# Products of a tile of ones ahead of the first sum of squares, and query tiles between the sums, in a hybrid decoder step

### What does this kernel compute?

```python
def rms_norm(x, w, eps=RMS_EPS):
    xf = x.astype(jnp.float32)
    y = xf * lax.rsqrt(jnp.mean(xf * xf, axis=-1, keepdims=True) + eps)
    return (y * w.astype(jnp.float32)).astype(x.dtype)
...
h = rms_norm(x, norm_mix[layer]) @ w_in[e]
qa, ka, va, qkv_b, z_b, beta_b, a_b = jnp.split(h, IN_SPLITS, axis=-1)
```

### Which lines change?

TensorE runs 26 products of the tile of ones with itself into a bank that nothing reads before it is written again, as soon as the tile is set. In the list of steps query tile 0 moves ahead of the sum of squares of chunk 1, and query tile 1 ahead of that of chunk 2, on every engine.

```diff
+WARM = 26
...
 def plan():
 
-    s = [("xsum", 0), ("xsum", 1), ("qa", 0), ("xsum", 2), ("qa", 1), ("qa", 2), ("qa", 3)]
+    s = [("xsum", 0), ("qa", 0), ("xsum", 1), ("qa", 1), ("xsum", 2), ("qa", 2), ("qa", 3)]
...
             pe.wait_ge(zeroed, 1)
+            for n in range(WARM):
+                pe.matmul(bank[:, 7, 0:P], ones[:, :], ones[:, :], start=True, stop=True)
             for st in STEPS:
```

### What did one profiled run look like?

How to read it: one execution, slowest core, us unless ns; L and a number is a source line. 1 busy time by engine, 2 the same in 40 slices (tenths; PEclk the granted TensorE clock), 3 DMA queues, 4 the chain that set the end, 5 groups by cost and what they waited for, 6 DMA issues and landing times. The chain is left out here.

```text
span 869.1 us, 14701 instructions; the slowest of 8 cores (864.6 to 869.1 us)
## 1 busy us (share of the span) xinstructions
PE 822.1 (95%) x6172; PEld 785.0 (90%) x6172; DVE 368.7 (42%) x847; ACT 273.4 (31%) x584; POOL 130.5 (15%) x155
## 2 busy tenths in 40 slices
PE   5899999999999999999999999999999788999994
PEld 3799999999998787888899899999999788999994
DVE  2815227386334685566543422221117963222101
ACT  4621212267623357454553320000011044200001
POOL 1043222214423000000000004400001900000000
PEclk9988999999999999999999999999999899999998
DMA  8813431622221300000201799844998502875502
GB/s 278 262 50 91 147 103 45 195 60 70 69 75 64 131 1 2 2 1 2 98 1 46 244 317 344 294 158 175 333 336 300 199 7 75 285 258 201 200 2 25
DMA packets 15601, 120.46 MB, mean 139 GB/s; under 512 B 1788, under 2 KB 4096, under 8 KB 8752
## 3 DMA queue, kind: packets, MB, share of 16 engines
q1 hardware_dynamic: 13856, 107.99, 36.9%
q0 software_dynamic: 1680, 11.54, 4.2%
HBM read 117.76 MB, written 2.67 MB: 139 GB/s over the span
## 5 line engine op out<-in xcount | busy, mean ns | idle before, releaser
L566 PE MATMUL bank<-xn_room,big 128*128 128x160 f32 (+1 forms) x912 | 118.2, 288 | 0.0
L566 PEld LDWEIGHTS bank<-xn_room,big 128*128 128x128 f32 x912 | 115.3, 191 | 0.0
L601 PE MATMUL bank<-gdn_room 128*128 128x128 f32 (+1 forms) x704 | 87.0, 273 | 4.0 <-DVE gdn_room L1421 3.9
L1639 POOL TENSOR_TENSOR wl<-ring,wh 128x1040 fp32r<-128x1040 f32 x25 | 66.6, 2683 | 154.9 <-ACT wh L894 154.9
L601 PEld LDWEIGHTS bank<-gdn_room 128*128 128x128 f32 (+1 forms) x704 | 80.4, 188 | 8.9 <-issue 8.2
L588 PE MATMUL bank<-xh,wl 128*128 128x384 f32 (+3 forms) x384 | 66.4, 317 | 4.2 <-DVE wl L1176 2.5
L588 PE MATMUL bank<-xh,wh 128*128 128x384 f32 (+3 forms) x384 | 68.9, 323 | 0.0
L1551 DVE TENSOR_TENSOR xn_room<-bank,xn_room 128x160 f32<-128x160 f32 (+1 forms) x44 | 13.6, 309 | 124.6 <-PE bank L566 113.3
L588 PE MATMUL bank<-xl,wh 128*128 128x384 f32 (+3 forms) x384 | 65.7, 315 | 0.0
L588 PEld LDWEIGHTS bank<-xh,wl 128*128 128x128 f32 x384 | 60.2, 197 | 4.8 <-DVE wl L1176 2.6
L588 PEld LDWEIGHTS bank<-xh,wh 128*128 128x128 f32 x384 | 60.4, 197 | 4.1 <-issue 3.5
(11 more groups left out here) (356 smaller groups left out, 1331.3 us busy)
## 6 DMA issues: line engine op xcount, KB each, us to landing
big<-in_w_gu SPq DMA_DIRECT2D x14, 2048.0 KB, 11.0
ring<-in_w_in SPq DMA_DIRECT2D x28, 520.0 KB, 4.7
big<-in_w_dn SPq DMA_DIRECT2D x8, 1408.0 KB, 7.1
gdn_room<-in_w_gu SPq DMA_DIRECT2D x4, 2048.0 KB, 17.0
ring<-in_w_gu SPq DMA_DIRECT2D x4, 2048.0 KB, 18.8
gdn_room<-in_w_dn SPq DMA_DIRECT2D x4, 1408.0 KB, 7.5
ring<-in_w_dn SPq DMA_DIRECT2D x4, 1408.0 KB, 7.1
ring<-in_w_out SPq DMA_DIRECT2D x2, 2048.0 KB, 14.0
```

What stands on the lines that cost most here:

```text
L566: mm = pe.matmul(out[0][:, u * E:u * E + E - c0], w[:, 2 * (j % 2) + u, k, :], xf[:, k, c0:E], start=(k == 0), stop=(k == KD - 1))
L601: mm = pe.matmul(out(b4(*job), h), lhs(h), rhs(h), start=True, stop=True)
L1639: pool.tensor_tensor(wl[:, s, :], w_raw[:, s, :], wh[:, s, :].bitcast(F32), ALU.subtract).then_inc(wl_done, 1)
```

### How long did it take before?

| | |
|---|---|
| time, median of 3 runs | 870.45 us (870.0 to 871.72) |
| the profiled execution's own time | 870.9 us |
| its span on the slowest core | 869.1 us (cores 864.6 to 869.1) |
| TensorE busy | 822.1 us, 95% of the span |
| VectorE, ScalarE, GpSimd busy | 368.7, 273.4, 130.5 us |
| mean granted TensorE clock by core | 0.973 to 0.978 |

### What was predicted before the run?

The prediction took a chain passing three times through TensorE, ScalarE and VectorE as the bound, with TensorE nearly always busy behind it. Loss of 4.5 us at full pace plus 3 for half pace, 7.5 in all, gave 878 us, range 872.5 to 883.

### Did it help?

Slower: a run takes 1.5% more time than it did.

The changed kernel takes 884.08 us (median of 4 runs, 883.48 to 884.53) against 870.49 us before: ratio 1.0154, 95% interval 1.0142 to 1.0166. It is 13.6 us slower. The profiled execution took 883.48 us, with a span of 881.7 us on its slowest core, core 2 (before: core 0, 869.1 us). TensorE is busy for 834.0 us instead of 822.1. The other engines do the same work in the same time to within 0.8 us.

The account below looks back on a forecast made before the run.

Parts of the forecast that it names:

- The order costs more than it gives: Query tiles 0 and 1 ahead of sums two and three: both sums wait for remainders, the third ending 38.7 instead of 32.2.
- The early products gain 2.6 us: First sum of squares: after 26 products it runs near full pace and ends near 12.2 instead of 14.8 us.
- 4.5 us of loss at full pace: Start of chunk 2 on VectorE: the later third sum delays it by 4.5 us, even with TensorE at full pace.
- Half pace at 3 us: Tile 0, rest of tile 1, third sum: low clock behind new waits adds up to 6 us, taken as 3.
- Two microseconds of slack ahead of chunk 2, and all of the rest reaches the end: VectorE free for chunk 2 about 2 us after its root could be ready; a later start reaches the end almost unshortened.
- The strongest way to the other side: Early products leave the clock high through 41 to 52 us, where half pace costs about 5 us, giving 868 us.

### Why the prediction had the direction right and the size too small

**Main cause.** The change makes the kernel 13.6 us slower because each query tile that was put between two sums of squares brought a wait of TensorE into the chain of sum, root, scaling and rounding that everything behind it hangs on, and because TensorE's clock fell to 1.2 GHz behind those waits and what followed ran at half pace. Scaling of chunk 2, which ends that chain, began 13.0 us later (48.7 instead of 35.7 us, median of the cores). With TensorE's waits filled with further products, chunk 2 began 5.9 us later than before and the kernel took 878.4 us, against 871.3 for the kernel before on that chip. So of the 13.0 us about 5.9 are the order itself and about 7.1 half pace, by the difference. The load of chunk 1 does not account for it, as its square began at 15.5 us in the changed kernel and at 15.4 with the waits filled (medians of the cores). Read row by row on the core that is slowest in the changed kernel, tile 0, the second sum, the rest of tile 1 and the third sum were together 8.0 us shorter with the waits filled.

**The order costs more than it gives: right.** The prediction said that tile 0 makes the second sum wait for the remainder of chunk 0, and tile 1 the third sum for a weight remainder that VectorE makes only after the second sum. Moved alone, tile 0 cost 6.2 us and tile 1 cost 7.8, 14.0 in sum; together they cost 13.6, so they nearly add up. The new order without the early products cost 14.8.

**The early products gain 2.6 us: this step failed too.** The prediction had the first sum at full pace and its end, with all that hangs on it, 2.6 us earlier. At full pace it was, 3.75 us on the slowest core instead of 6.60. But it ended only 1.3 us earlier (13.1 instead of 14.4 us, medians of the cores). The 26 products ran until 8.8 to 9.9 us, and on six of the eight cores the first sum followed them without a wait, 1.7 to 2.6 us after ScalarE had begun to square chunk 0, where the kernel before began it 1.2 us after; the products themselves held it up there. Of the 1.3 us the rounding of chunk 0 saw 0.5 (16.9 instead of 17.4), and with the products alone in the kernel the time was the same, ratio 1.000 (0.9991 to 1.001). On ScalarE the square of chunk 1 stands ahead of the rounding of chunk 0, and in the changed kernel it waited 1.1 to 2.0 us for the load of chunk 1. With the products alone, on one core half of chunk 0 was scaled at about 15.7 us (14.08 and half of 3.28), yet ScalarE stood idle until the load let the square begin at 16.96, and the rounding began at 18.35. The Trainium skill, page "TensorE: Matmul & The Clock Gate", section "Architectural detail: the array is 16× 32×32, not 1× 128×128", says that ScalarE's queue is strict first in, first out. This trace agrees, as the rounding, ready at 15.7 us, began 2.6 us later, behind the square that was not ready. The prediction went by the durations behind the first sum and did not ask whether the load was in.

**4.5 us of loss at full pace: nearly right.** With TensorE's waits filled it was 5.9 by the median of all cores, and 5.6 on the six cores whose clock stayed up. The 1.1 to 1.4 us between are less than the 2.6 that the prediction had credited to the early products.

**Half pace at 3 us: the step that failed.** The prediction named the mechanism, a low clock behind the new waits, and the three places (tile 0, the rest of tile 1, the third sum). It added half pace there up to 6 us and took 3, without a row to say so. It measured 7.1. The second sum, which the prediction reckoned at 5.4 us, is a part of that: it took 6.8 to 7.7 over the cores. With 5.9 and 7.1 in place of 4.5 and 3 the sum gives 883.5 us. The clock did not recover soon after each wait: on the slowest core of the changed kernel it stood at 0.50 to 0.51 from 18 to 28 us, through all of tile 0 and 4.7 us of the second sum, and at 0.50 from 38 to 45 us, through the rest of tile 1 and nearly 4 us of the third sum. The second sum took 7.69 us and the third 7.31 on the slowest core, against 5.36 at full pace. The kernel before already had such a stretch, with a clock of 0.53 over 6 us behind a wait of 2.47 us; its length, and not a middle guess, was the size to use. The Trainium skill, page "TensorE: Matmul & The Clock Gate", section "What's actually happening", says that the throttled clock is TensorE's default and that activity releases it, to one of two levels. The traces agree, with 0.50 behind the waits of the changed kernel and 1.00 on six cores where the waits were filled.

**Two microseconds of slack ahead of chunk 2, and all of the rest reaches the end: right.** On the slowest cores the third sum ended 16.6 us later and chunk 2 began 14.6 us later, so 2.0 us of slack were used up. By the median of the cores chunk 2 began 13.0 us later, and the time grew by 13.6. From the start of chunk 2 to its last instruction a core took 829.5 to 833.7 us before and 829.4 to 831.9 in the changed kernel. In each of the six variants the time followed the start of chunk 2 to within 1.2 us. On single cores it need not: with the waits filled two cores that began chunk 2 at 41.4 and 41.1 us ended 6 to 8 us ahead of one that began it at 41.2, with a mean granted clock of 0.986 and 0.983 instead of 0.975.

**The strongest way to the other side**, early products that keep the clock up to 52 us, did not come about: after the first sum TensorE waited 5.2 us for the rounded x, and the clock was at 0.51 behind it. The stretch at half pace that was to go came later, at 0.50 from 56 to 64 us.

### What carries over to other kernels?

A step that is ready early may still be a bad filler if a part of it hangs on a later link: on an engine that runs in order, what stands behind it inherits its wait, so each moved step has to be asked for its last operand and not for its first. Count a new wait on TensorE twice, once for itself and once for the half pace that may follow it, and size that by the longest such stretch in the trace of before. Products ahead of a step gain nothing where another wait, here for a load, decides when the next step starts, and too many of them hold up the step that they were to help. Here 26 of them ahead of a wait of 4.3 us changed nothing, and 42 more inside the waits brought chunk 2 forward by 7.1 us and the time down from 13.6 to 7.1 us above before.

### What did the runs show of the hardware that was not expected?

The recorded clock says 1.00 from the first microsecond, where the products show that it was not. Windows of TensorE in the changed kernel, core 2:

```profile
0.00:3.00 3.00, 1.93 (x9) 1.00 0.25 50
...
5.00:7.00 2.00, 2.00 (x20) 1.00 0.94 265
```

Each product of the ones tile shows as two instructions of 128 columns. The same instruction took 214 ns in the first stretch (1.93 us for 9) and 100 ns in the second, so the first ran at half pace under a clock given as 1.00. The first sum of the kernel before, 413 ns an instruction under 1.00, is read in the same way: at the start the duration of the instructions tells the level, not the recorded clock.

How soon the clock came back differed widely: in the kernel before about 4 us after the second sum had begun at 17.07, in the changed kernel about 10 us after tile 0 had begun at 18.5, though TensorE had no wait from there to the end of the second sum. What made the difference was not tested.

Nor did half pace follow every such wait. In the kernel before, the second sum of core 4 began behind a wait of 2.95 us, longer than the 2.30 of core 0, and ran at full pace, 2.85 us for each half, with a granted clock of 1.00 from 16 to 24 us:

```profile
16.34 2.85 PE L629 MATMUL bank<-big,ones 128*128 128x384 f32 x8 [2.95 <-ACT big L881]
...
20.18 2.85 PE L629 MATMUL bank<-big,ones 128*128 128x384 f32 x8 [0.99 <-ACT big L881]
```
